# Stick-breaking attention: the causal mask moves from matmuls into the scan, joined heads' biases into the sigmoids, and the page turns into the weights' banks

**Trace summary.** How to read it: one execution, slowest core, us unless ns; L and a number is a source line. 1 busy time by engine, 2 the same in 40 slices (tenths; PEclk the granted TensorE clock), 3 DMA queues, 4 the chain that set the end, 5 groups by cost and what they waited for, 6 DMA issues and landing times. The chain is left out here.

```text
span 1837.1 us, 27695 instructions
## 1 busy us (share of the span) xinstructions
PE 1782.3 (97%) x9975; PEld 1410.7 (77%) x9975; DVE 968.4 (53%) x1837; ACT 761.7 (41%) x1589; POOL 267.1 (15%) x324
## 2 busy tenths in 40 slices
PE   4899999999999999999999999999999999999998
PEld 2678787878787878777788777888877877677677
DVE  4554445453535353553446455676616567777652
ACT  3752323232323232332335333443327567878620
POOL 2000000000000000000000021101104455545300
PEclk8899999999999999999999999999999999999999
DMA  9222212121313131465434477424455448884352
GB/s 333 87 81 74 84 69 88 65 91 62 94 59 94 59 94 59 156 218 163 139 80 150 168 226 252 139 83 131 142 153 121 120 117 246 193 215 152 116 171 97
DMA packets 153833, 240.67 MB, mean 131 GB/s; under 512 B 13224, under 2 KB 102240, under 8 KB 152705
## 3 DMA queue, kind: packets, MB, share of 16 engines
q1 hardware_dynamic: 136714, 179.76, 33.1%
q0 software_dynamic: 17024, 59.66, 9.2%
HBM read 177.98 MB, written 61.42 MB: 130 GB/s over the span
## 5 line engine op out<-in xcount | busy, mean ns | idle before, releaser
L480 PE MATMUL rt_acc<-rt_w_hi,rt_h_hi 128*128 128x512 f32 x504 | 203.3, 403 | 1.0 <-DVE rt_h_lo L1022 1.0
L482 PE MATMUL rt_acc<-rt_w_hi,rt_h_lo 128*128 128x512 f32 x504 | 197.2, 391 | 0.0
L481 PE MATMUL rt_acc<-rt_w_lo,rt_h_hi 128*128 128x512 f32 x504 | 196.5, 390 | 0.0
L1690 POOL TENSOR_TENSOR pa_take<-pa_take,pa_after_key 128x512 f32<-128x512 f32 (+2 forms) x160 | 159.9, 1002 | 170.7 <-DVE pa_after_key L2022 164.8
L1065 DVE TENSOR_TENSOR rt_by_cos<-rt_raw,rt_cos 128x256 f32<-128x256 f32 (+1 forms) x72 | 30.5, 424 | 243.9 <-ACT rt_raw L895 243.9
L906 ACT COPY rt_qk_t<-rt_tr 128x256 f32<-128x256 f32 (+1 forms) x72 | 26.0, 361 | 278.6 <-PE rt_tr L714 278.6
L2976 PE MATMUL kq_acc<-kq_w_hi,kq_h 128*128 128x512 f32 x320 | 128.6, 402 | 0.0
L2979 PE MATMUL kq_acc<-kq_w_hi,kq_h 128*128 128x512 f32 x320 | 125.1, 391 | 0.0
L2977 PE MATMUL kq_acc<-kq_w_lo,kq_h 128*128 128x512 f32 x320 | 124.7, 390 | 0.0
L482 PEld LDWEIGHTS rt_acc<-rt_w_hi,rt_h_lo 128*128 128x128 f32 x504 | 94.6, 188 | 20.6
L480 PEld LDWEIGHTS rt_acc<-rt_w_hi,rt_h_hi 128*128 128x128 f32 x504 | 94.8, 188 | 19.2 <-DVE rt_h_lo L1022 1.4
(11 more groups left out here) (414 smaller groups left out, 4209.4 us busy)
## 6 DMA issues: line engine op xcount, KB each, us to landing
ro_a_raw<-retained SPq DMA_DIRECT2D x14, 1024.0 KB, 6.0
op_ada<-in_ada_w SPq DMA_DIRECT2D x8, 1024.0 KB, 13.0
rt_w_raw<-in_ret_w_in SPq DMA_DIRECT2D x16, 512.0 KB, 5.1
rt_w_raw<-in_ret_w_in SPq DMA_DIRECT2D x8, 1024.0 KB, 7.8
rt_old<-in_state_ret SPq DMA_DIRECT2D x8, 1024.0 KB, 5.7
rt_g_raw<-in_ret_w_in SPq DMA_DIRECT2D x8, 1024.0 KB, 5.1
out_st_sample<-rt_new POOLq DMA_DIRECT2D x8, 1024.0 KB, 7.8
k_cols<-kq_parts POOLq DMA_DIRECT2D x16, 512.0 KB, 3.9
```

The costliest lines, as they stand in the source:

```text
L480: nc.tensor.matmul(dst, h_hi[:, k, cols], w_hi[:, k, :], start=k == 0, stop=False)
L481: nc.tensor.matmul(dst, h_hi[:, k, cols], w_lo[:, k, :], start=False, stop=False)
L482: last = nc.tensor.matmul(dst, h_lo[:, k, cols], w_hi[:, k, :], start=False, stop=k == KD - 1)
L1690: nc.gpsimd.tensor_tensor(own, own, later, ALU.mult).then_inc(weighed, 1)
```

**Starting point.**

| what | value |
|---|---|
| median of three runs | 1837.95 us (1836.25 to 1839.77) |
| the profiled execution: its own time | 1838.77 us |
| its span, first to last instruction | 1837.1 us |
| TensorE matmuls, share of the span | 97% |
| VectorE, ScalarE, GpSimd | 53%, 41%, 15% |
| mean granted TensorE clock | 0.991 |

**Task.**

```python
def stick_breaking(q, k, v, q_pos, k_pos, bias):
    # z[t,s] = q_t . k_s / sqrt(d) + bias_h ; only keys s < t count
    z = jnp.einsum('bqhd,bkhd->bhqk', qi, k) * scale + bias_f
    mask = k_pos[None, :] < pi[:, None]
    log_keep = jnp.where(mask, jax.nn.log_sigmoid(-z), 0.0)
    tail = lax.cumsum(log_keep, axis=3, reverse=True)
    tail_excl = jnp.concatenate([tail[..., 1:], zeros], axis=-1)
    w = jnp.where(mask, jnp.exp(jax.nn.log_sigmoid(z) + tail_excl), 0.0)
    return jnp.einsum('bhqk,bkhd->bqhd', w, v)
```

**Change tried.** Three edits go together.

The mask: L1765 and its operands are gone. In the first piece of a unit the scan has `max` in place of `bypass` as its second operation, a seed of 0, and as its second tensor a PSUM bank `eye` that holds zeros and, in its last 128 columns, the identity. So the running value stays 0 over the keys after the query, becomes 1 at the query's own column, and is the product from there on. All other scans read one column of `eye` and ignore it. For this all units end at the same column of the ring (with a 0 behind it), units of block 0 of even pairs and block 1 of odd pairs in a small second ring `after_small`. `last_reader` follows from the new places.

The bias: L1762 is gone. ScalarE's sigmoids of a joined piece are done head by head, each with its head's bias as operand: four instructions of half the width in place of two.

The turns: the bank `kq` is now `eye`, so new rows and pages are turned in the two `wt` banks, in one sequence with the weights' turns (`turns`). A turn waits until what stood two turns before it in that sequence is copied. The turns of pages 2 to 7 come six pieces earlier or so (`sample_at[b - 2] + 2` in place of `+ LAG + 5`); the waits of `attend_sample` and of the page turns on scans, and of scans on page copies, are gone.

```diff
-        def key_column(p):
-
-            u = pieces[p].u
-            return pieces[p].c0 + (SEQ // 2 if where(u)[1] < NPT // 2 and u % 2 else 0)
+        def key_column(p):
+
+            end = 2 * P if in_small(p) else SEQ
+            return end - (where(pieces[p].u)[1] + 1) * P + pieces[p].c0
...
-            ready = sample_at[b - 2] + LAG + 5 if b >= 2 else max(page_slots, default=max(new_slots) + 1) + 1
+            ready = max(sample_at[b - 2] + 2 if b >= 2 else 0, max(page_slots, default=max(new_slots) + 1) + 1)
...
+        turns = []
+        for p in range(NPC + LAG):
+            turns += [("new", new_slots[p])] if p in new_slots else []
+            turns += [("page", page_slots[p])] if p in page_slots else []
+            turns += [("weights", p - LAG)] if p >= LAG else []
+        turn_of = {what: n for n, what in enumerate(turns)}
+        def turning(kind, which):
+            return wt[:, turn_of[kind, which] % 2, :]
+        def wait_turning(engine, kind, which):
+            n = turn_of[kind, which]
+            if n < 2:
+                return
+            kind, which = turns[n - 2]
+            if kind == "weights":
+                wait_taken(engine, which)
+            elif kind == "page":
+                engine.wait_ge(sk_taken, 4 * which[0] + which[1] + 1)
+            elif which < 2:
+                engine.wait_ge(new_taken, which + 1)
+            else:
+                engine.wait_ge(sa_ready, 1)
...
-                    if len(at.heads) == 2:
-                        head = 2 * pair + hh
-                        nc.tensor.matmul(dst, share[:], bias_parts[:, head:head + 1].to_broadcast([P, n]), start=False, stop=False)
-                    last = nc.tensor.matmul(dst, q_lo[pair % 2][:, hh, queries], keys, start=False, stop=not own)
-                    if own:
-                        last = nc.tensor.matmul(dst[:, n - P:n], ident_r[:], far_r[:], start=False, stop=True)
+                    last = nc.tensor.matmul(dst, q_lo[pair % 2][:, hh, queries], keys, start=False, stop=True)
...
-                pe.wait_ge(scanned, scans_before(p + LAG, False))
...
+                for part, dst in enumerate((keep[:, p % KR], take(p))):
+                    for i in range(at.scans):
...
+                        last = nc.scalar.activation(dst[:, cols], z[:, p % 2, cols], ACT.Sigmoid, scale=(2 * part - 1) * DH ** -0.5, bias=shift)
...
-                    seed = 1.0 if at.first else ring[:, c0 + n:c0 + n + 1]
-                    nc.vector.tensor_tensor_scan(ring[:, c0:c0 + n][:, ::-1], k[:, ::-1], unread(p, n), seed, ALU.mult,
-                                                 ALU.bypass).then_inc(scanned, 1)
+                    if at.first:
+                        opening, seed, join = eye[:, 0, NB - n:][:, ::-1], 0.0, ALU.max
+                    else:
+                        opening, seed, join = unread.to_broadcast([P, n]), ring[:, c0 + n:c0 + n + 1], ALU.bypass
+                    nc.vector.tensor_tensor_scan(ring[:, c0:c0 + n][:, ::-1], k[:, ::-1], opening, seed, ALU.mult, join).then_inc(scanned, 1)
```

More of the change, by code:

```diff
@@ L1437, in last_reader @@
                 return max([q for q in range(p) if pieces[q].b is not None], default=None)
-            return max([q for q in range(p) for (h, a, b) in keys_read(q) for (g, c, d) in keys_written(p)
-                        if h == g and a < d and c < b], default=None)
+            return max([q for q in range(p) if pieces[q].b is None for (*h, a, b) in keys_read(q)
+                        for (*g, c, d) in keys_written(p) if h == g and a < d and c < b], default=None)
         LAG, TR, WR, KR = 3, 5, 4, 3
@@ L1506, in attention @@
         assert G_END + 4 < HALF
-        UNREAD = slice(NB - 1, NB)
-        GATES_TAKEN = G_END + 3
-        def beside_sums(p):
-            return any(s + LAG + 1 <= p <= s + LAG + 4 for s in sample_at)
-        def from_turns(p):
-            return p < GATES_TAKEN or beside_sums(p + 1)
-        def unread(p, n):
-            return (kq if from_turns(p) else acc)[:, 0, UNREAD].to_broadcast([P, n])
-        def scans_before(p, turns):
-            return scans_done(max(q for q in range(p) if from_turns(q) == turns))
         taken_slots = set()
@@ L1898, in stick @@
             def stick(p):
[L1899 removed]
+                at = pieces[p]
                 act.wait_ge(scored, p + 1)
@@ L1904, in stick @@
                     act.wait_ge(w_turned, p - TR + 1)
-                dst, src = (keep[:, p % KR, 0:n], take(p)[:, 0:n]), z[:, p % 2, 0:n]
-                if len(at.heads) == 2:
-                    nc.scalar.activation(dst[0], src, ACT.Sigmoid, scale=-(DH ** -0.5)).then_inc(remains, 1)
-                    nc.scalar.activation(dst[1], src, ACT.Sigmoid, scale=DH ** -0.5).then_inc(sticks, 1)
-                    return
-                if at.b is not None:
-                    against, towards = sa.bias[:, 1:2], sa.bias[:, 0:1]
-                else:
-                    head = 2 * where(at.u)[0] + at.heads[0]
-                    against, towards = bias[:, 1, head:head + 1], bias[:, 0, head:head + 1]
-                nc.scalar.activation(dst[0], src, ACT.Sigmoid, scale=-(DH ** -0.5), bias=against).then_inc(remains, 1)
-                nc.scalar.activation(dst[1], src, ACT.Sigmoid, scale=DH ** -0.5, bias=towards).then_inc(sticks, 1)
+                signals = (remains, sticks)
+                for part, dst in enumerate((keep[:, p % KR], take(p))):
+                    for i in range(at.scans):
+                        if at.b is not None:
+                            shift = sa.bias[:, 1 - part:2 - part]
+                        else:
+                            head = 2 * where(at.u)[0] + at.heads[i]
+                            shift = bias[:, 1 - part, head:head + 1]
+                        cols = slice(i * at.n, (i + 1) * at.n)
+                        last = nc.scalar.activation(dst[:, cols], z[:, p % 2, cols], ACT.Sigmoid, scale=(2 * part - 1) * DH ** -0.5, bias=shift)
+                    last.then_inc(signals[part], 1)
             def take_w(p):
```

110 lines of the change are left out of this document (46 added, 64 removed).

**Predicted.** TensorE's instruction stream was taken to set the pace, ScalarE next. The terms -16.3 + 3.7 + 1.2 + 0.8 + 0.6 = -10.0 us took the median from 1837.95 to 1828.0 us, range 1820 to 1835 us.

**Outcome.** Run time went down by 0.7%.

The changed kernel takes 1826.9 us, the median of four runs of 1824.5 to 1831.2 us; a fifth, 2205.2 us at a granted clock of 0.751, is left out, and with it the median would be 1828.6. The kernel before took 1839.3 us beside it (median of five), 12.4 us more. The ratio is 0.993, with a 95% interval of 0.9911 to 0.9948: faster by 0.7%. The forecast was 1828.0 us. The profiled execution took 1828.6 us with a span of 1827.0 us, so it stands against the 1837.1 us of before's span, 10.1 us more.

The account below looks back on a forecast made before the run.

Parts of the forecast that it names:

- What leaves TensorE's stream, -16.3 us: In attention, 64 bias and 128 mask matmuls removed save 16.3 us by distances between starts; by durations 45 us.
- What ScalarE gets, 0.49 us for a joined piece: Half-width sigmoids with a bias operand cost ScalarE 0.49 us more per joined piece, 15.7 us over 32 pieces.
- How much of it lands on the path?: ScalarE's added sigmoid time delays TensorE by 3.0 us in attention's second part and 0.7 in the first, +3.7 us.
- The waits of the shared banks, 1.2 and 0.8 us: In mid-attention, piece 71's weights' turn waits for `sa_ready`, +1.2 us; the wait for the samples' inputs grows, +0.8 us.
- Page and weights alternating, 0.6 us: While pages are turned, weights' turns wait for the copy of the turn just before of their kind: +0.6 us.
- the first rival: In attention, ScalarE's idle time absorbs the half-width sigmoids, only bank waits stay: -13.7 us, 1824 us; chance 25%.
- Shorter by about 10 us, with nothing else moved: Profile forecast: attention, from the first score to the last `attend`, shortens by about 10 us, nothing else moving.
- the fourth: Rival: during page turns one weights' bank puts TensorE and ScalarE in step: +12.4 us, 1850 us; chance 9%.
- the second: Rival: ScalarE takes over in attention's second part, which gains 2 us or less: -5.8 us, 1832 us; chance 15%.

Follow-up runs that it names:

- one_bias: Changed kernel with one full-width sigmoid of each kind per joined piece, leaving out the second head's own bias: 1828.1 us, 12.9 us less than before.
- mask_alone: Changed kernel with the bias matmuls and joined sigmoids put back, so only mask in the scan and shared banks: 1837.5 us, 3.5 us lower than before.
- quarters: Changed kernel with each joined head's sigmoid cut in two, four instructions where there were two: 8.1 us less than the kernel before.
- rows_later: Changed kernel with the three turns of the samples' new rows three pieces later: 1826.0 us, 14.3 us less than before.
- rows_in_acc: Changed kernel with the samples' new rows and biases turned in the gates' bank instead of a weights' bank: 10.8 us less than before.
- no_mask: Kernel before with the bias edit and without the mask matmuls, later keys not hidden, old scans, places and page bank kept: 13.5 us less than before.
- three_mends: Changed kernel with samples' rows turned in the gates' bank and three pieces later, and score 1 and scan 0 ahead of the projections: 1822.1 us, 18.2 less than before.
- four_mends: As `three_mends`, with VectorE instead of ScalarE copying the second part's 12 joined pieces' weights: 1822.5 us, 19.3 us less than before.
- two_scores_first: Changed kernel with score 1, its sigmoids and scan 0 ahead of the first slices of the projections: 12.5 us less than before.
- joined_on_vector: Changed kernel with the second part's 12 joined pieces' weights copied by VectorE instead of ScalarE: 1831.1 us, 10.6 us less than before.
- old_page_places: Changed kernel with pages 2 to 7 turned at the pieces where they stood before: 10.4 us less than the kernel before.

**Why the prediction came out right, and where it did so by chance.**

The time was forecast as 1828.0 us and is 1826.9. The difference was forecast as 10.0 us and is 12.4 by the medians and 10.1 between the two traces, from which the steps are read:

- **What leaves TensorE's stream, -16.3 us.** Right, by distances and not durations. Of the 13.7 us that lie in the steady stretches 11.8 arrived, all of the first part's. Its 45 us by durations would have been far off.
- **What ScalarE gets, 0.49 us for a joined piece.** Right: 0.46 (4 x 0.36 - 0.98), and 0.44 for the narrow ones (4 x 0.25 - 0.56). ScalarE's share of the second part is 148.25 of 171.32 us, 87%, as forecast. VectorE's first scans kept 1.22 us for 512 columns (in its timeline):

```profile
1541.02 1.22 DVE L2024 TENSOR_TENSOR_SCAN pa_after_key<-pa_keep,pa_eye 128x512 f32<-128x512 f32 x1
```

- **"How much of it lands on the path?", 3.7 us.** This is the term that was mis-sized. For the second part I had taken 3.0 us. `one_bias` gives 0.7 for the halving, and all that the bias edit lost there on top of the mask edit is 1.7, so the term is 0.7 to 1.7 us. For the first part I had taken 0.7: nothing is lost between pieces 8 and 68, but piece 3's score waits 1.33 us, and 0.82 with the bias edit undone (`mask_alone`), so 0.5 us are lost at the start. The mechanism that I gave for it, scores that wait longer for the sigmoids, isn't seen in the second part of the changed kernel (3.7 us of such waits for 4.7 before); it shows in `quarters`, at two to three times the price for each us of ScalarE's.
- **The waits of the shared banks, 1.2 and 0.8 us.** Sized as they came: 1.25 us at piece 71's weights, and the inputs' wait 2.5 for 1.7. That the inputs' wait is on the path is shown by the trace of `rows_later`, and not for `sa_ready`, whose removal alone (`rows_in_acc`) didn't show in the time.

```profile
1529.07 1.11 PE L1726 MATMUL pa_wt<-ident,sa_new_rows 64*128 64x64 f32 x8 [2.46 <-DMA sa_by_group<-in_by_group]
...
1539.52 0.41 PE L1773 MATMUL pa_wt<-ident,pa_take 128*128 128x128 f32 x2 [1.25 <-DVE sa_bias L2041]
```

- **Page and weights alternating, 0.6 us.** Nothing that shows, by `no_mask`.
- **What I had not in the sum.** The granted clock: 3.4 us more at half in the middle and 3.4 us at the start, 1.7 us each by the half that is lost, 3.4 us together; a wait at piece 3's score 0.6 us longer (most of it ScalarE's, as said); and some 1.5 us in the second part whose cause stays open, of which up to 1.0 may be ScalarE's too. They stand where the ScalarE term was too large.

So 3.6 us too much for ScalarE and the pages (3.0 by `one_bias`, and 0.6) met 5.5 us that I hadn't counted. With these put right the sum is -10.0 - 3.6 + 5.5 = -8.1 us, where the spans differ by 10.1: of the 2.0 us between, 0.4 lie ahead of attention, 0.4 behind it, and 1.2 I can't assign. The total was right partly by chance, in a second way too: 12.4 us by the medians is nearer to the first rival's 13.7 than to my 10.0, and my 1828.0 us was taken from 1837.95 us, where the kernel before came to 1839.3 beside the changed one; from there it would have been 1829.3, 2.4 us off. "Shorter by about 10 us, with nothing else moved" holds roughly for the total (from the first score to the last `attend` it is 9.3 us) and not for its parts. Of the rivals, the first, in which all arrives, is the nearest to the mechanism, the fourth has no share at all, and the second begins some 8 us of ScalarE's work further on. One reading of mine was off by 0.1 us: 34 of the 64 one-head pieces' mask matmuls start after 1543 us, not 36.

**What to carry to other kernels.**

Take distances between starts, not durations, for what a matmul in a full stream is worth: here 4.9 us by distances were 5.2 us in the stretch in which TensorE waits for little. Work added to an engine that is off the path can be nearly free, and the next dose cost half its size (0.7 us for 4.2, then 4.1 us for 8.4), so bound it by adding more of it rather than by a share. Compare waits over the same stretch before you say that one has grown. When one engine gets faster, look at the few places where it waits for something that doesn't get faster (a DMA chain, a copy on another engine): moving three small turns three pieces later made attention 5.1 us shorter in the trace, where the change itself made it 8.9 us shorter, though the medians show only 1.9 us of it.

**What the runs showed of the hardware.**

- The clock went to half in the middle for 3.4 to 13.7 us in all eleven traces in which TensorE waits 1.6 to 4.9 us for the samples' inputs, before's among them, and in none of the three without this wait (`rows_later`, `three_mends`, `four_mends`). The length differed from kernel to kernel with the same code there (3.4 us in `two_scores_first`, 13.7 in `joined_on_vector`).
- Its price is seen best at the start. To piece 8 the changed kernel, `rows_later`, `old_page_places` and `joined_on_vector` have the same code; all wait 1.33 us at piece 3's score. The first two had a second stretch of 3.4 us there and stand at +0.6 and +0.7 us, the others had none and stand at -0.9: 1.5 to 1.6 us, close to the 1.7 us of half of 3.4. So a wait of this length is followed by a fall of the clock in some executions and not in others. `rows_in_acc`, the same code again, had not even the first stretch, which all of these have at 1370 to 1374 us, and stands at -2.6: 1.6 to 1.7 us more.
- So a wait of 2.3 us came with up to 6.8 us of lost clock (half of 13.7, an estimate), three times its length, and part of the spread between runs of one kernel comes with it: the changed kernel's runs at a mean clock of 0.992 took 1824.5 and 1825.2 us, those at 0.989 and 0.987 took 1828.6 and 1831.2.
